# The normed tiles of the MLA stage turned by DMA transposes in place of TensorE products and VectorE copies

### Which function is being tuned?

```python
h = rmsnorm(x, norm_in_g[l])
proj = h @ w_in[l]
(cq, ckv, kr, gate_mla, gq, gk, gv, gk_low, gate_gla, merge_a, merge_b) = split_in(proj)
cq = rmsnorm(cq, q_norm_g[l])
q = (cq @ w_uq[l]).reshape(b, s, MLA_HEADS, MLA_NOPE + MLA_ROPE)
...
o_mla = mla_attention(q_nope, q_rope, k_nope, k_rope, v_mla).reshape(b, s, MLA_WIDTH)
y_a = (o_mla * jax.nn.silu(gate_mla)) @ w_mla_br[l]
```

### What does the change do?

The units T are gone, and with them the TensorE transposes, the VectorE copies and their share of the budget. SyncE asks for 32 DMA transposes per block (4 tiles of 128 tokens by 8 groups of 128 features), each from `hn` into `hT`. For block 0 it does so after the first loads, for block b + 1 after the rotary queries of block b were sent, tile by tile as they are normed. The first projection L waits for the last of the 32, and so does the store of `hT`; the loads of the next `x` stand behind that store now, and the squares that overwrite `hn` wait for the transposes. The angles are computed at the unit L 0.

```diff
--- before.py
+++ after.py
@@ -136,16 +136,16 @@
 
 
         def pass_M(wreg):
-            UNITS = ([("T", t) for t in range(4)] + [("L", c) for c in range(3)] + [("K", 0), ("S", 0), ("K", 1), ("G", 0), ("S", 1)]
+            UNITS = ([("L", c) for c in range(3)] + [("K", 0), ("S", 0), ("K", 1), ("G", 0), ("S", 1)]
                      + [("G", c) for c in range(1, 4)] + [("Q", i) for i in range(4)] + [("R", 0), ("X", 0), ("X", 1)]
                      + [("N", i) for i in range(4)] + [("V", t) for t in range(4)])
-            PIECES = {"T": 8, "L": 8, "K": 8, "S": 3, "G": 8, "R": 8, "X": 3, "N": 2, "V": 2, "Q": 3}
+            PIECES = {"L": 8, "K": 8, "S": 3, "G": 8, "R": 8, "X": 3, "N": 2, "V": 2, "Q": 3}
 
             def size(u):
                 return 2 if u == ("S", 1) else PIECES[u[0]]
 
             def cost(u):
-                return size(u) * (0.25 if u[0] == "T" else 1.0)
+                return float(size(u))
 
             TOTAL = sum(cost(u) for u in UNITS)
 
@@ -224,7 +224,7 @@
                 u_out = [signal("M_u_out%d" % i) for i in range(4)]
                 powc_set, ms_eps = signal("M_powc_set"), signal("M_ms_eps")
                 sumsq, rstd, normed = signal("M_sumsq"), signal("M_rstd"), signal("M_normed")
-                turned, hT_full = signal("M_turned"), signal("M_hT_full")
+                hT_in = signal("M_hT_in")
                 ang, trig = signal("M_ang"), signal("M_trig")
                 proj_ps, proj_cp, low_sq = signal("M_proj_ps"), signal("M_proj_cp"), signal("M_low_sq")
                 low_ln, low_rs, low_n, gate = signal("M_low_ln"), signal("M_low_rs"), signal("M_low_n"), signal("M_gate")
@@ -276,18 +276,9 @@
 
                         def unit(b, u):
                             kind, c = u
-                            if kind == "T":
-                                pe.wait_ge(*normed.at(b, c))
-                                o = take((b, u), hT_full.at(b, c))
-                                tp = ps[o].bitcast(BF16)
-                                for k in range(8):
-                                    ins = pe.transpose(out=tp[:, k * 128:(k + 1) * 128], in_=hn[c][:, k * 128:(k + 1) * 128], identity=ident[:])
-                                    if k == 7:
-                                        ins.then_inc(*turned.mark(b, c))
-                                    yield 0.25
-                            elif kind in ("L", "K"):
+                            if kind in ("L", "K"):
                                 if kind == "L" and c == 0:
-                                    pe.wait_ge(*hT_full.at(b, 3))
+                                    pe.wait_ge(*hT_in.at(b, 3, 7))
                                     if b == 0:
                                         pe.wait_ge(*w_at["wMa"].at(0))
                                 yield from project(b, u, wM, (0 if kind == "L" else 384) + c * 128, 128)
@@ -399,20 +390,29 @@
                             tok = 512 * b + 128 * t
                             sp.dma_start(out=xt[t][:], in_=x[tok:tok + 128, :]).then_inc(*x_in[t].mark(b, t, by=16))
 
+                        def turn(b):
+                            if b:
+                                sp.wait_ge(*proj_ps.at(b - 1, "R", 0))
+                                sp.wait_ge(*h_out.at(b - 1))
+                            for t in range(4):
+                                sp.wait_ge(*normed.at(b, t))
+                                for c in range(8):
+                                    sp.dma_start(out=hT[:, c, 128 * t:128 * t + 128], in_=hn[t][:, 128 * c:128 * c + 128],
+                                                 transpose=True).then_inc(*hT_in.mark(b, t, c, by=16))
+
                         def positions(b):
                             if b:
                                 sp.wait_ge(*ang.at(b - 1, 4))
                             sp.dma_start(out=posi[:], in_=pos[0:1, 512 * b:512 * b + 512].partition_broadcast(128)).then_inc(*pos_in.mark(b, by=16))
 
                         def after(b, u):
-                            if u == ("T", 0) and b + 1 < 8:
-                                for t in range(4):
-                                    load(b + 1, t)
-                            elif u == ("T", 3):
-                                sp.wait_ge(*hT_full.at(b, 3))
+                            if u == ("L", 0):
+                                sp.wait_ge(*hT_in.at(b, 3, 7))
                                 sp.dma_start(out=hu[b, :, 0:8, :], in_=hT[:]).then_inc(*h_out.mark(b, by=16))
                                 if b + 1 < 8:
                                     positions(b + 1)
+                                    for t in range(4):
+                                        load(b + 1, t)
                             elif u == ("X", 0):
                                 cols = slice(slot(b) * 128, slot(b) * 128 + 512)
                                 sp.wait_ge(*kr_mul.at(b, 4))
@@ -426,11 +426,14 @@
                                     sp.wait_ge(*q_rot.at(b, r))
                                     for h in range(8):
                                         sp.dma_start(out=qT[b % 2][64 + 16 * r:80 + 16 * r, h, :], in_=qr[16 * h:16 * h + 16, r, :]).then_inc(*q_rope.mark(b, by=16))
+                                if b + 1 < 8:
+                                    turn(b + 1)
 
                         for t in range(4):
                             load(0, t)
                         sp.dma_start(out=gin_bc[:], in_=g_in.partition_broadcast(128)).then_inc(*w_at["gin"].mark(0, by=16))
                         positions(0)
+                        turn(0)
                         for b in range(8):
                             for u in UNITS:
                                 after(b, u)
@@ -510,7 +513,7 @@
                         def stats(b, t):
                             act.wait_ge(*x_in[t].at(b, t))
                             if b:
-                                act.wait_ge(*turned.at(b - 1, t))
+                                act.wait_ge(*hT_in.at(b - 1, 3, 7))
                                 act.wait_ge(*rstd.at(b - 1, t))
                             act.activation(out=hn[t][:], in_=xt[t][:], func=AF.Square, scale=1.0 / 32,
                                            accum_out=st[:, t:t + 1]).then_inc(*sumsq.mark(b, t))
@@ -608,15 +611,8 @@
 
                         def after(b, u):
                             kind, c = u
-                            if kind == "T":
-                                tp = ps[bank[b, u]].bitcast(BF16)
-                                dve.wait_ge(*turned.at(b, c))
-                                if b and c == 0:
-                                    dve.wait_ge(*h_out.at(b - 1))
-                                dve.tensor_copy(out=hT[:, :, c * 128:(c + 1) * 128], in_=tp.rearrange("p (c t) -> p c t", c=8)).then_inc(*hT_full.mark(b, c))
-                                if c == 3:
-                                    angles(b)
-                                return
+                            if u == ("L", 0):
+                                angles(b)
                             dve.wait_ge(*proj_ps.at(b, *u))
                             if kind in ("L", "K", "G"):
                                 if free_slot(b, u):
```

### What does the profiler show before the change?

One profiled execution on the slowest core, in us unless ns is written; L12 is line 12 of the kernel. 1 busy time (PEld: TensorE's weight loads), 2 busy tenths in 40 slices (PEclk: granted clock), 3 DMA queues, 4 the chain that ended last, 5 costly groups with the idle time before them and its releaser, 6 DMA issues. The chain is left out here.

```text
span 1820.5 us, 26517 instructions; the slowest of 8 cores (1811.0 to 1820.5 us)
## 1 busy us (share of the span) xinstructions
PE 1430.4 (79%) x6984; PEld 637.3 (35%) x6984; DVE 878.5 (48%) x1297; ACT 828.4 (46%) x1186; POOL 405.7 (22%) x569
## 2 busy tenths in 40 slices
PE   3676778787776877759999928998999999999742
PEld 1232333333233333324444413444444444444321
DVE  4656464537565543115655532455445545555432
ACT  2253748586536577825454412333333433343221
POOL 1112121212223212111111111223322332232210
PEclk9686989998879899979999959999999999999976
DMA  9313020302030005089112014213222131212110
GB/s 197 59 60 93 7 93 7 93 7 75 25 93 13 35 10 87 7 151 184 53 36 71 13 49 141 73 50 106 87 72 96 55 114 51 96 50 73 28 48 36
DMA packets 44283, 122.66 MB, mean 67 GB/s; under 512 B 7263, under 2 KB 19824, under 8 KB 41072
## 3 DMA queue, kind: packets, MB, share of 16 engines
q1 hardware_dynamic: 27360, 96.89, 16.1%
q0 software_dynamic: 16784, 24.10, 8.1%
HBM read 102.98 MB, written 33.69 MB: 75 GB/s over the span
## 5 line engine op out<-in xcount | busy, mean ns | idle before, releaser
L564 ACT ACTIVATE pT<-ps 128x1024 bf16<-128x1024 f32 (+1 forms) x320 | 279.3, 892 | 205.7 <-PE ps L360 180.5
L376 PE MATMUL ps<-pT,V 128*128 128x512 bf16 (+3 forms) x640 | 189.4, 373 | 28.1 <-ACT dn L553 18.2
L272 PE MATMUL ps<-hT,wreg 128*128 128x512 bf16 (+1 forms) x640 | 183.9, 407 | 27.6 <-DVE hT L616 10.2
L360 PE MATMUL ps<-qT,kT 96*128 96x512 bf16 (+3 forms) x640 | 185.5, 373 | 16.6 <-ACT pT L564 15.2
L1176 PE MATMUL ps<-wreg,wP 128*128 128x512 bf16 x512 | 122.6, 383 | 21.1 <-DMA wreg<-hu 21.1
L1338 ACT ACTIVATE sa<-ps 128x512 bf16<-128x512 f32 x128 | 75.9, 593 | 126.1 <-PE ps L1176 72.3
L1226 PE MATMUL ps<-wpg,x1nT 128*128 128x512 bf16 x512 | 122.9, 396 | 5.6 <-ACT x1nT L1358 5.6
L1406 DVE TENSOR_TENSOR t<-ps,sa 128x512 bf16<-128x512 f32 x128 | 85.4, 685 | 82.7 <-PE ps L1181 55.0
L670 DVE TENSOR_TENSOR pT<-pT,tri 128x256 bf16<-128x256 bf16 x128 | 37.6, 296 | 178.4 <-ACT pT L564 178.3
L798 PE MATMUL ps<-hTG,wreg 128*128 128x512 bf16 x512 | 119.9, 379 | 2.7 <-DVE qt L999 2.6
L469 POOL TENSOR_TENSOR dn<-dn,sg 128x512 f32<-128x512 f32 x32 | 36.7, 1148 | 381.5 <-ACT dn L556 381.1
(11 more groups left out here) (165 smaller groups left out, 2452.2 us busy)
## 6 DMA issues: line engine op xcount, KB each, us to landing
xt<-x SPq DMA_DIRECT2D x32, 512.0 KB, 7.1
xtP<-x SPq DMA_DIRECT2D x32, 512.0 KB, 4.1
out<-xtP SPq DMA_DIRECT2D x32, 512.0 KB, 2.9
hu<-hT SPq DMA_DIRECT2D x8, 1024.0 KB, 4.8
hTG<-hu SPq DMA_DIRECT2D x8, 1024.0 KB, 6.7
wreg<-hu SPq DMA_DIRECT2D x4, 2048.0 KB, 9.4
hu<-hu SPq DMA_DIRECT2D x4, 2048.0 KB, 9.7
hu<-ua POOLq DMA_DIRECT2D x32, 128.0 KB, 2.1
```

The lines of the kernel that those rows point to most:

```text
L272: ins = pe.matmul(ps[o][0:width, :], lhsT=w[:, k, col:col + width], rhs=hT[:, k, :], start=k == 0, stop=k == 7)
L360: ins = pe.matmul(ps[o][:, c0:512], lhsT=kT[0:96, 2 * i + hh, T * 128:(T + 1) * 128], rhs=qT[b % 2][0:96, 2 * i + hh, c0:512], start=True, ...
L376: ins = pe.matmul(ps[4 + hh][:, c0:512], lhsT=V[:, T, i, hh:hh + 2, :].rearrange("p a d -> p (a d)"), rhs=pT[f % 3][:, hh, c0:512], start= ...
L564: act.activation(out=pT[f % 3][:, :, c0:512], in_=big[:, 2 * (f % 2):2 * (f % 2) + 2, c0:512], func=AF.Exp, scale=SCALE).then_inc(*prob.ma ...
```

### How fast was the old version?

| | us |
|---|---|
| time, median of 3 runs | 1824.81 (1824.39 to 1830.05) |
| time of the profiled execution | 1822.44 |
| span of its slowest core (cores 1811.0 to 1820.5) | 1820.5 |
| TensorE matmul busy | 1430.4 (79%) |
| VectorE busy | 878.5 (48%) |
| ScalarE busy | 828.4 (46%) |
| GpSimd busy | 405.7 (22%) |
| DMA | 122.66 MB, mean 67 GB/s |

### What did the forecast say?

The prediction took the time from the last normed tile to hT at the eight block changes as what counts: 190 (seven changes) + 20 (block 0) + 10 (clock) - 20 (turning removed) = +200 us, so 2025 us, range 1905 to 2190 us.

### Faster or slower?

The edit cost 15.5% of the run time.

| | before | after |
|---|---|---|
| time, us | 1822.32 to 1830.05 (4 runs) | 2108.35 and 2109.47 |
| ratio | 1 | 1.1553 (95% interval 1.1509 to 1.1597) |
| time of the profiled execution, us | 1822.44 | 2109.47 |
| span of its slowest core, us | 1820.5 | 2107.9 |

The kernel became 15.5% slower, by some 284 us.

What follows compares the result with a forecast made beforehand.

Steps and rivals of the forecast that it cites:

- What counts is the passage from the last normed tile to `hT` at eight block changes, not busy time: MLA stage: TensorE stands still in its fixed order until all of hT is there; seven changes give about 190 us.
- The queue reaches the transposes late, behind the rotary requests, some 4 us before they are needed: SyncE's queue: 16 rotary DMAs end at 246.75 us, so transposes start near 246.8 us, some 4 us before the projection could.
- A transpose costs 0.65 to 1.3 us, likeliest 0.9: SyncE's queue, per block: 32 transposes and a landing make 31 us, of which 27 us stand open.
- It costs more than a small plain DMA, probably because it has 128 short rows: SyncE's queue: a transpose goes at least at the small DMAs' 0.63 us, probably more, as each carries 128 short rows.
- Block 0 costs about 20 us: First block: nothing hides its transposes, which start near 21 us beside the weight loads; first projection before at 29.0 us.
- The lower clock after each stall may add 10 us: After each stall: a lower clock may add 10 us to the sum.
- Taking the turning out frees about 3 us per block, 20 us in all: Each block: 8 transposes and a copy, four times, go away, freeing perhaps 3 us, some 20 us in all.
- The way to the other side, requests that go at well under 0.33 us: Transposes run while last normed tiles and value projections are made, nothing stands open: 1805 us; chance of faster 0.05.

### Why was the prediction right in its direction and low in its size?

The main cause: SyncE asks for 32 transposes per block, and each holds its queue for 1.23 us, whether it turns 32 KB or, as measured, 256 KB. So the queue takes 40.6 us for a block, and `hT` is there 42 us after the queue comes to it; that is at the very end of the block before, when TensorE has only 2.4 to 6.6 us of other work left. TensorE stood still for 326.7 us in 8 waits, and the kernel went from 1824 to 2109 us. With the same data turned by 4 requests per block the time was 1844 to 1851 us; with 32 transposes per block (for seven of the eight blocks) beside the old turning, into a tile that nothing reads, it was 1829 to 1832 us.

Point by point:

- *What counts is the passage from the last normed tile to `hT` at eight block changes, not busy time.* Right. VectorE lost 22 us of work and TensorE its turning, and the time rose by 284 us. The transposes into a tile that nothing reads cost 5 us, so the wait is what costs the rest.
- *The queue reaches the transposes late, behind the rotary requests, some 4 us before they are needed.* Right: at one change it came to them at 347.25 us, 0.2 us behind the last rotary request, and TensorE was out of work at 352.8 us, 5.5 us later.
- *A transpose costs 0.65 to 1.3 us, likeliest 0.9.* This is the term that was mis-sized. It measured 1.23 us by itself and 1.27 us in the train. With that figure the prediction's own sum (32 requests, 2 us for the landing, less the 4 us) gives 32 x 1.27 + 2 - 4 = 38.6 us open per change, and 36.9 us were measured ((326.7 - 68.5) / 7), where 27 had been forecast: 258 us over seven changes instead of the 190 forecast, 68 of the 84 us that the forecast fell short by.
- *It costs more than a small plain DMA, probably because it has 128 short rows.* Right that it costs more, wrong as a reason. With plain copies of the same 128-row pieces in place of the transposes, a request took 0.64 us in the train, like a rotary one of 16 rows (0.63 us), and a transpose of 8 times the pieces took 1.26 us. In these runs the price goes by the request and its kind, and hardly by its size.
- *Block 0 costs about 20 us.* It was 40 us (first projection at 68.5 instead of 29.0 us). Its train has nothing to hide behind and took 46.3 us beside the weight loads. With 4 requests per block the first projection still came at 48.7 us, and this is the larger part of what that kernel lost: its store of `hT` was 20.5 us late in block 0 and 14.8 us late in block 7, its pass G 25.3 us late.
- *The lower clock after each stall may add 10 us.* Right in size, though no row read before the change stood behind it. In the 4 us after one wait of 36 us the granted clock was 0.50 (its lower level, 1.2 GHz), 0.77 in the next 4 and 1.00 (2.4 GHz) then; at the same opening the kernel before shows 0.69, 0.88 and 1.00. TensorE was busy throughout these 12 us. The difference is 0.19 x 4 + 0.11 x 4 = 1.2 us of full speed, and the same working over all seven changes gives 10 us.
- *Taking the turning out frees about 3 us per block, 20 us in all.* Right in kind, somewhat low. TensorE's turning took 22.3 us before, and it stood for the copies into `hT` for another 16.4 us. After, TensorE waits 36.9 us per change, and the stores of `hT` fall behind by only 33.9 us: 3.0 us come back per change, with the clock's loss of 1.4 us already in it, so some 31 us in all without that loss. With 4 requests per block it waited (64.1 - 48.7) / 7 = 2.2 us per change and gained 0.8 us net, which is 3.0 us again.
- *What the sum left out.* Some 10 us came behind the last opening, with 32 requests and with 4; of these, 4.8 us are a longer wait for the last rotary copies (5.8 us instead of 1.0), and some 3 us are attention matmuls that now fall behind that opening (448 in place of 440, about 0.38 us each); the rest is not accounted for. The longer span is thus made up of 258 us of waits at the changes, 40 us for block 0, 10 us for the clock, 31 us given back, and 10 us behind the last opening: 287 us. The 31 us are what this sum leaves over, not a count of their own.
- *The way to the other side, requests that go at well under 0.33 us.* It did not come near: the fastest transpose took 1.10 us, and the fastest plain copy of such a piece 0.48 us.

The Trainium skill, page "DMA: Bandwidth & Descriptors", section "Rules for kernel authors", advises to coalesce small transfers, since below 64 KB one pays mostly overhead. The runs agree: transposes of 32 KB moved at 26 GB/s, and those of 256 KB at 153 GB/s. The Trainium skill's page "Advanced Engine Details and Errata", section "X-Bar Transpose (TRN2)", has transposing DMAs as fast as ordinary ones; for 32 KB requests the runs show otherwise (1.27 us against 0.64 us in a train), and they decide.

What stays open: which unit spends the fixed 1.23 us, SyncE in making the request or a handshake behind it. The traces show only that the queue's entry lasts that long while the DMA engines are mostly idle. Two ways to start earlier were not tried. The queue could come to the transposes ahead of the 16 rotary requests: at the change told above these held it from 337.0 to 347.0 us, and the four normed tiles were done at 339.9, 342.5, 345.1 and 347.7 us. And with the tiles normed a block earlier and a second `hT`, the transposes could run beside the attention steps; a second `hT` alone would not do, since the tiles come that late.

### What carries over to other kernels?

Price small DMAs by their requests before their bytes: multiply the requests by the pace that the queue shows, and ask which engine waits for the last of them. Turn as much as you can in one request; 4 requests in place of 32 gave back all but 1.2% here. Moving work from busy engines to an idle queue gains nothing if the queue can start only when its result is already wanted: TensorE and VectorE had done this turning between the attention steps of the same passage, with 10.2 us of waiting in front of the projections in all.

### What was not expected of the hardware?

- A transposing request holds SyncE's queue for 1.23 us with 32 KB and 1.26 us with 256 KB; a plain one of 32 KB takes 0.60 us. From request to landing, medians were 2.4 us, 3.3 us and 1.9 us.
- The page's count of DMA packets rose by more than the data's rows, by 32 for each transposing request: 256 of them added 40,960 packets (160 each, for 128 rows), 32 of eight times the size 33,791 (1,056 each, for 1,024). The plain copies added 144 each.
- With the turning gone, TensorE waited 5.8 us for the queries of block 7 (5.5 us with 4 requests per block), against 1.0 us before. The load of pass G's weights is asked for 1.3 us before the queue is through with the last rotary copies, where it was 0.1 us before, and the slowest rotary copy took 5.4 us to land in place of 3.0 us; that the load slows them is not shown by a run of its own.
